# A chunk ring that grows during the kernel, and plain float32 products in pairs of column groups for the values and the down product

## The diff under test

The chunks go through a ring of 4 slots, to which 4 slots are added after the last keys, 4 after the local values and 2 after the inputs are weighed. The four steps of group 0 come first, and their keys are made with plain float32 products from chunks that aren't split. The values of group 0 are projected from the window (`local_values`) and then weighed; those of groups 1 and 2 are still weighed first and then projected, now with plain float32 products, two heads at a time in two column groups of TensorE (and four at a time for the halo rows). The value and down products of the feed-forward part are plain float32 products in two column groups as well, so their chunks aren't split. Queries, strided keys, local values, the output and the gate use three fp32r products throughout. VectorE rotates the queries after they are turned, and computes the taps and the hidden values; GpSimd makes the low parts of seven query chunks. The second layer norm works on 128 partitions by 512, with a small product that joins the two halves' statistics.

```diff
+def chunk_order():
+    order = [("k", 0)]
+    for i in range(LOCALS):
+        order += [("k", i + 1)] if i + 1 < LOCALS else []
+        order += [("q", i)]
+    for i in range(LOCALS, STEPS):
+        order += [("q", i), ("k", i)]
+    order += [("local", p) for p in range(PAIRS)]
+    order += [("v", u) for u in range(UNITS // 2)]
+    order += [("out", p) for p in range(PAIRS)]
     for c in range(UPS + LAG):
         order += [("gate", c), ("value", c)] if c < UPS else []
         order += [("down", c - LAG)] if c >= LAG else []
     return order
...
+SPLIT = [n for n, (what, c) in enumerate(ORDER) if what in ("q", "local", "out", "gate") or what == "k" and c >= LOCALS]
+SPLIT_AT = {n: m for m, n in enumerate(SPLIT)}
+def low_parts():
+    made, counts = [], {"dve": 0, "pool": 0}
+    for n in SPLIT:
+        what, c = ORDER[n]
+        by = "pool" if what == "q" and c > LOCALS else "dve"
+        counts[by] += 2
+        made.append((by, counts[by]))
+    return made
...
+RING, TURNED_SLOTS, NAT_SLOTS, LOCAL_SLOTS = 4, 4, 2, 4
...
+            def first_keys():
+                w = cols(slot(0))
+                for q in range(QUARTERS):
+                    pe.wait_ge(first_in[q], 32)
+                    for hh in range(2):
+                        for k in range(2 * q, 2 * q + 2):
+                            last = mm(local_key_bank(0)[:, hh, :], w[:, k, hh * E:(hh + 1) * E], xw[:, k, :],
+                                      start=k == 0, stop=k == KT - 1)
+                last.then_inc(k_ready, 1)
...
+            def local_values(p):
+                n = AT["local", p]
+                if p == 0:
+                    pe.wait_ge(k_terms, key_parts(STEPS - 1))
+                if p >= 2:
+                    pe.wait_ge(local_stored, p - 1)
+                high, low = (cols(t) for t in parts_of(n))
+                for first, count, c in ((ROWS, BACK, 0), (0, ROWS, CW)):
+                    o, ws = bank[0:count, LOCAL_BANK + p % 2, c:c + CW], slice(first, first + count)
+                    for k in range(KT):
+                        if c == 0 and k % 4 == 0:
+                            split_half(n, k // 4)
+                        mm(o, xwh[:, k, ws], high[:, k, :], start=k == 0, stop=False)
+                        mm(o, xwl[:, k, ws], high[:, k, :], start=False, stop=False)
+                        last = mm(o, xwh[:, k, ws], low[:, k, :], start=False, stop=k == KT - 1)
+                last.then_inc(local_ready, 1)
...
+            def own_out(h):
+                return bank[h % 2 * OWN:(h % 2 + 1) * OWN, OWN_BANK, h // 2 * E:(h // 2 + 1) * E]
+            def halo_out(h):
+                return bank[h % 4 * 32:h % 4 * 32 + HALO, HALO_BANK, h // 4 * E:(h // 4 + 1) * E]
+            def weigh_local():
+                pe.wait_ge(p_stored0, PAIRS)
+                pe.wait_ge(local_stored, PAIRS)
+                pe.wait_ge(masked, STEPS)
+                for v, pt in ((vloc[:, 0, :], pt_back), (vloc[0:ROWS, 1, :], pt_rows)):
+                    begins = pt is pt_back
+                    for h in range(H):
+                        mm(own_out(h), own_rows(pt[:, h, :, :]), v[:, h * E:(h + 1) * E], start=begins and h < 2, stop=False,
+                           skip_group_check=True)
+                    for h in range(H):
+                        mm(halo_out(h), halo_rows(pt[:, h, :, :]), v[:, h * E:(h + 1) * E], start=begins and h < 4, stop=False,
+                           skip_group_check=True)
...
             def values(s):
-                n = V0 + s // 2
-                pe.wait_ge(y_low, s + 1)
-                pe.wait_ge(low_ready, 2 * n + s % 2 + 1)
-                h3, l3 = rows(wh[n % SPLITS][:, :])[:, s % 2, :], rows(wl[n % SPLITS][:, :])[:, s % 2, :]
-                a, b = yh[s % 2], yl[s % 2]
+                n = AT["v", s // 2]
+                if s % 2 == 0:
+                    arrived(n)
+                pe.wait_ge(y_stored_act, s + 1)
+                pe.wait_ge(y_stored_dve, s + 1)
+                w = rows(slot(n))[:, s % 2, :]
                 for h in range(H):
-                    o, es_ = bank[0:ROWS, O_BANK + h // 4, (h % 4) * E:(h % 4 + 1) * E], slice(h * E, (h + 1) * E)
-                    mm(o, a[:, h, :], h3[:, es_], start=s == 0 and h % 4 == 0, stop=False, skip_group_check=True)
-                    mm(o, a[:, h, :], l3[:, es_], start=False, stop=False, skip_group_check=True)
-                    last = mm(o, b[:, h, :], h3[:, es_], start=False, stop=s == V_STEPS - 1, skip_group_check=True)
-                    if s == V_STEPS - 1 and h == H // 2 - 1:
-                        last.then_inc(o_half, 1)
+                    mm(own_out(h), own_rows(y[:, s % 2, h, :, :]), w[:, h * E:(h + 1) * E], start=False, stop=s == UNITS - 1,
+                       skip_group_check=True)
+                for h in range(H):
+                    last = mm(halo_out(h), halo_rows(y[:, s % 2, h, :, :]), w[:, h * E:(h + 1) * E], start=False,
+                              stop=s == UNITS - 1, skip_group_check=True)
                 last.then_inc(v_done, 1)
...
+            def value_up(c):
...
+                w = cols(slot(n))
+                for k in range(KT):
+                    for f in range(2):
+                        last = mm(bank[f * OWN:(f + 1) * OWN, VALUE_BANK + c % 2, 0:P], x1own[:, k, :], w[:, k, f * P:(f + 1) * P],
+                                  start=k == 0, stop=k == KT - 1)
...
+            def down(c):
+                n = AT["down", c]
+                pe.wait_ge(hidden_ready, c + 1)
+                w = rows(slot(n))
                 for f in range(2):
+                    if c == UPS - 1 and f == 0:
+                        pe.wait_ge(last_half_in, 16)
+                    elif f == 0 or c == UPS - 1:
+                        arrived(n)
                     for half in range(2):
+                        last = mm(bank[half * OWN:(half + 1) * OWN, F_BANK, :], hid[:, c % 2, f, :], w[:, f, half * S:(half + 1) * S],
+                                  start=c == 0 and f == 0, stop=c == UPS - 1 and f == 1)
+                last.then_inc(down_done if c < UPS - 1 else f_ready, 1)
...
             def rope_q(i):
+                dv.wait_ge(q_turned, i + 1)
+                if i == 0:
+                    dv.wait_ge(pads_ready, 1)
                 if i >= 2:
+                    dv.wait_ge(s_ready, i - 1)
+                q = bank[:, QT_BANK, 0:2 * ROWS].rearrange("p (h n) -> p h n", h=2)
+                cos, sin = (coretab[:, t:t + ROWS].rearrange("p (o n) -> p o n", o=1) for t in (T_COS, T_SIN))
+                by_cos, swapped = qt[:, i % 2, 0, :, :], qt[:, i % 2, 1, :, :]
+                tt(by_cos, q, cos.broadcast_to([P, 2, ROWS]), ALU.mult)
+                tt(swapped[HALF:, :, :], q[0:HALF, :, :], sin[0:HALF, :, :].broadcast_to([HALF, 2, ROWS]), ALU.mult)
+                tt(swapped[0:HALF, :, :], q[HALF:, :, :], sin[HALF:, :, :].broadcast_to([HALF, 2, ROWS]),
+                   ALU.mult).then_inc(q_terms, 1)
+                dv.wait_ge(q_terms, i + 1)
+                by_row = lambda t: t.rearrange("p h (j r) -> p h r j", r=RES)
+                tt(qpad[:, i % 2, :, :, 0:J], by_row(by_cos), by_row(swapped), ALU.add).then_inc(q_stored, 1)
...
+            def taps(c):
+                dv.wait_ge(up_turned, c + 1)
                 if c >= 2:
+                    dv.wait_ge(gated, c - 1)
+                g = [bank[:, FT_BANK + c % 2, f * ROWS:(f + 1) * ROWS] for f in range(2)]
+                new = CONV - 1
                 for f in range(2):
                     t = 2 * c + f
+                    ts_(cv[:, c % 2, f, :], g[f][:, HALO:], convp[:, new * FT + t:new * FT + t + 1],
+                        convp[:, CONV * FT + t:CONV * FT + t + 1], ALU.mult, ALU.add).then_inc(tap, 1)
+                for back in range(1, CONV):
                     for f in range(2):
+                        t, o = (new - back) * FT + 2 * c + f, cv[:, c % 2, f, :]
+                        dv.wait_ge(tap, 6 * c + 2 * (back - 1) + f + 1)
+                        stt(o, g[f][:, HALO - back:ROWS - back], convp[:, t:t + 1], o, ALU.mult, ALU.add).then_inc(tap, 1)
+            def hidden(c):
+                dv.wait_ge(gated, c + 1)
+                if c >= 2:
+                    dv.wait_ge(down_done, c - 1)
+                v = bank[:, FT_BANK + c % 2, 2 * ROWS:2 * ROWS + P].rearrange("p (f n) -> p f n", f=2)
+                tt(hid[:, c % 2, :, :], act[:, c % 2, :, :], v, ALU.mult).then_inc(hidden_ready, 1)
...
-            def sum_hidden(c):
-                pool.wait_ge(value_used, c + 1)
-                if c >= 2:
-                    pool.wait_ge(hidden_high, c - 1)
-                add(hid[:, c % 2, :, :], vs[:, c % 2, 0, :, :], vs[:, c % 2, 1, :, :], ALU.add).then_inc(hidden_ready, 1)
-            def hidden_lo(c):
-                pool.wait_ge(hidden_ready, c + 1)
-                pool.wait_ge(hidden_high, c + 1)
```

(171 more changed lines are left out.)

1071 lines of the change are left out of this document (451 added, 620 removed).

## The computation

```python
S, D, H, E, D_FF = 512, 1024, 8, 128, 2816        # float32 throughout, one layer
qkv = (x @ w_in).reshape(1, S, 3, 3, H, E)        # 3 groups of heads, each with q, k, v
q = rotary(qkv[:, :, :, 0], cos, sin) * E ** -0.5
k = rotary(qkv[:, :, :, 1], cos, sin)
v = qkv[:, :, :, 2]
for g, (window, dilation) in enumerate(((128, 1), (512, 4), (2048, 16))):
    o, lse = dilated_window_group(q[:, :, g], k[:, :, g], v[:, :, g], window, dilation)
w = softmax(stack(lses), axis=0)                  # the three groups are merged, head by head
x = layer_norm(alpha * x + (sum(w * outs) @ w_out))
gate, val = split(x @ w_up)                       # 2816 columns each
conv = conv_b + sum(conv_w[t] * gate[rows shifted by t - 2] for t in range(3))
x = layer_norm(alpha * x + (silu(conv) * val) @ w_down)
```

## Where the time went without the edit

| | before |
|---|---|
| time, median of 3 runs (lowest to highest) | 411.79 us (411.15 to 422.9) |
| span of the profiled execution | 409.6 us |
| TensorE busy | 348.0 us (85%) |
| VectorE busy | 289.8 us (71%) |
| ScalarE busy | 199.6 us (49%) |
| GpSimd busy | 147.2 us (36%) |
| chain of waits, by engine | PE 57%, POOL 17%, DVE 11%, ACT 5%, DMA 5%, issue 5% |
| `wl` on VectorE (135 halves of chunks) | 168.2 us |
| `wh` on ScalarE (133 halves of chunks) | 134.4 us |
| down product waiting for `hids` of GpSimd | 15.5 us, 9 times |
| read from HBM | 84.6 MB, 207 GB/s over the span |

### One profiled run, no edit

How to read it: one execution, slowest core, us unless ns; L and a number is a source line. 1 busy time by engine, 2 the same in 40 slices (tenths; PEclk the granted TensorE clock), 3 DMA queues, 4 the chain that set the end, 5 groups by cost and what they waited for, 6 DMA issues and landing times.

```text
span 409.6 us, 6241 instructions; the slowest of 8 cores (406.0 to 409.6 us)
## 1 busy us (share of the span) xinstructions
PE 348.0 (85%) x2456; PEld 297.3 (73%) x2456; DVE 289.8 (71%) x393; ACT 199.6 (49%) x323; POOL 147.2 (36%) x130
## 2 busy tenths in 40 slices
PE   0876979999999987999599999989898877779671
PEld 0775868787787877887378999976786666667550
DVE  2585798865985984965543699988886666666656
ACT  3461734241451451451233588867386666666531
POOL 0025842652252252244000000010246777777730
PEclk9995999999999996999679999999999899998966
DMA  7999356955145045330899997659599999910001
GB/s 182 348 331 333 121 203 182 317 203 206 31 175 205 14 193 206 87 119 0 266 324 341 334 345 274 220 175 323 180 297 326 334 346 350 358 45 2 0 1 26
DMA packets 12813, 85.26 MB, mean 208 GB/s; under 512 B 1624, under 2 KB 1820, under 8 KB 3184
## 3 DMA queue, kind: packets, MB, share of 16 engines
q1 hardware_dynamic: 12400, 83.75, 60.3%
q0 software_dynamic: 384, 1.11, 1.1%
HBM read 84.60 MB, written 0.26 MB: 207 GB/s over the span
## 4 chain that ended last, share of the span: by engine, by line
PE 57%; POOL 17%; DVE 11%; ACT 5%; DMA 5%; issue 5%; SPq 0%; DVEq 0%; ACTq 0%; POOLq 0%
PE bank L385 8%; PE bank L387 8%; PE bank L386 8%; POOL qrot L1155 6%; DMA raw_a<-in_w_qk 5%; DVE wl L924 4%; PE bank L518 4%; POOL cv L1204 4%; POOL hids L1228 3%; PE bank L535 3%; PE bank L537 3%; PE bank L536 3%; PE bank L570 3%; PE bank L663 3%; PE bank L608 3%
## 5 line engine op out<-in xcount | busy, mean ns | idle before, releaser
L924 DVE TENSOR_TENSOR wl<-raw_a,wh 128x1024 fp32r<-128x1024 f32 x70 | 89.2, 1327 | 12.9 <-ACT wh L723 8.6
L924 DVE TENSOR_TENSOR wl<-raw_b,wh 128x1024 fp32r<-128x1024 f32 x65 | 79.0, 1245 | 10.5 <-ACT wh L723 10.5
L723 ACT ACTIVATE wh<-raw_a 128x1024 fp32r<-128x1024 f32 x68 | 67.4, 1049 | 16.7 <-DMA raw_a<-in_w_qk 11.5
L723 ACT ACTIVATE wh<-raw_b 128x1024 fp32r<-128x1024 f32 x65 | 67.0, 1058 | 2.5 <-PE bank L570 2.5
L1160 POOL TENSOR_TENSOR krot<-krot 128x512 f32<-128x512 f32 (+1 forms) x23 | 29.4, 1279 | 89.7 <-DVE krot L968 89.7
L385 PE MATMUL bank<-xth,wh 128*128 128x512 f32 x128 | 51.4, 402 | 1.3 <-DVE krot L968 1.3
L387 PE MATMUL bank<-xth,wl 128*128 128x512 f32 x128 | 50.6, 395 | 0.0
L386 PE MATMUL bank<-xtl,wh 128*128 128x512 f32 x128 | 50.5, 395 | 0.0
L1155 POOL TENSOR_TENSOR qrot<-qrot 68x256 f32<-68x256 f32 x12 | 34.2, 2847 | 28.4 <-DVE qrot L952 28.4
L535 PE MATMUL bank<-wh,yh 128*68 128x128 f32 x192 | 39.5, 240 | 0.8 <-DVE yl L1042 0.7
L385 PE MATMUL bank<-wh,xwh 128*68 128x256 f32 x96 | 28.1, 293 | 13.0 <-DVE wl L924 13.0
(11 more groups left out here) (142 smaller groups left out, 842.3 us busy)
## 6 DMA issues: line engine op xcount, KB each, us to landing
raw_a<-in_w_qk SPq DMA_DIRECT2D x23, 1024.0 KB, 7.3
raw_b<-in_w_up SPq DMA_DIRECT2D x18, 1024.0 KB, 10.0
raw_b<-in_w_v SPq DMA_DIRECT2D x9, 1024.0 KB, 12.8
raw_b<-in_w_down SPq DMA_DIRECT2D x9, 1024.0 KB, 10.7
raw_a<-in_w_up SPq DMA_DIRECT2D x4, 1024.0 KB, 7.7
raw_a<-in_w_v SPq DMA_DIRECT2D x3, 1024.0 KB, 6.3
raw_a<-in_w_out SPq DMA_DIRECT2D x3, 1024.0 KB, 28.2
xnat<-in_xt SPq DMA_DIRECT2D x2, 1024.0 KB, 9.9
```

The source lines that it names most:

```text
L723: act_(wh[n % SPLITS][:, hs], raw(n)[:, hs], ACT.Copy).then_inc(high_ready, halves_done(n))
L924: tt(wl[n % SPLITS][:, hs], raw(n)[:, hs], wh[n % SPLITS][:, hs].bitcast(F32), ALU.subtract).then_inc(low_ready, halves_done(n))
```

## A guess before measuring

TensorE was taken to bound nearly every stage, with holes where it waits for the small engines. Savings of 19 (keys), 10 (values), 22 (feed-forward) and 4 us (norm) sum to 55: 411.8 - 55 = 357 us, range 341 to 378.

## Timing with the edit

The edit saved 10.3% of the run time.

The kernel after the change takes 369.2 us (median of 4 runs, 367.94 to 369.94), beside 411.56 us for the kernel before on the same chip: a ratio of 0.8971, 95% interval 0.8948 to 0.8995. That is 42.4 us less. Some executions, the 422.9 us of before among them, ran with the cores of one die at a lower clock; the ratios leave them out.

A forecast was written before the change was run, and what follows sets the result against it.

The forecast's parts named there:

- column groups side by side: In value, down and projection products: column groups run side by side, as eight plain products start within 0.3 us.
- the way to a slower kernel: Pairs of 64 columns don't overlap: about 2 us more a step, 3.5 us a round, about 425 us; slower 0.03.
- The feed-forward term: Feed-forward stage: without GpSimd's chain a round falls from 8.7 to 6.7 us, 22 us less over eleven.
- the last term: End of the kernel: the last 20 us hold 8.7 us of TensorE work; the joined norm saves 4 us.
- transfers to be the next limit: Feed-forward stage: transfers, at 173 GB/s against 318 earlier, have room but become the next limit.
- The value term: Value stage: sixteen steps save 8 us, projecting the local values directly saves 2 us, together 10 us.
- the price of a value step: Value stage: a step costs TensorE about 1.3 us instead of 1.85 us for 24 triple products at 77 ns.
- The key term: Key stage: earlier strided keys, one local step of about 9 us behind them, steps 0.5 us shorter: 19 us less.
- the start of the strided keys: Key stage: strided keys start from about 50 us instead of 56.45 us.

## Looking back

### Why the prediction was right, and where its terms were off

**The main cause of the 42.4 us.** The feed-forward stage gave 30.6 us of them. In it the value and down products no longer need split chunks, which leaves VectorE with 20 subtractions of low parts instead of 54 (24.2 instead of 65.1 us) and ScalarE with 28.0 us of work instead of 67.0, and GpSimd's chain of taps, sum and split (70.6 us busy) went. TensorE's idle time fell from 19.7 to 1.0 us, and its busy time from 89.5 to 77.5 us. Of these 12 us some 5.5 are its own work, 0.5 us a round; an estimate from the granted clock of the stage (0.92 before, 0.97 after) puts the other 6 down to the clock. So about 25 of the 30.6 us came with the work that the small engines lost.

Neither part of that work does it alone: with the chain alone put back the kernel took 2.9 us more, with a split load alone 15.9 us more, with both 37.2 us more, and then the down product waited 27.6 us for GpSimd, as it had for 15.5 us before. In that last run TensorE had the products of the kernel after and was still busy 85.2 us in the stage, at a clock of 0.92. Ten subtractions more were put back than had gone, 12 us of VectorE, which fits the 37.2 being more than the 30.6 us of the stage; no run put back exactly what had gone. That the two feed each other has a visible side: the same 80 instructions of GpSimd took 44.4 us with the chain alone and 69.3 us with the splits beside it, and its first tap operation never took over 399 ns and then up to 2468 ns. How much of the surplus is this, and how much is the hidden product standing behind subtractions in VectorE's own queue, was not separated. The Trainium skill, "SBUF — State Buffer", section "Who interferes with whom", says that a VectorE `tensor_tensor` with both inputs in SBUF contends with GpSimd's reads, and that the order of issue decides which of the two blocks; the 399 and 2468 ns agree with that.

**The condition: column groups side by side.** The prediction took eight plain products starting within 0.3 us as proof that column groups overlap, and named their not overlapping as the way to a slower kernel, at about 425 us. Both held in direction: with all products sent to one column group the kernel took 446.1 us, 76 us more than with pairs and 8% more than the kernel before. Eight plain products of 128 columns took 1.89 us in one column group and 1.02 us in pairs. Paired, they cost TensorE about what the split products did: in a round without waits the value products take 1.8 us and took 2.0, the down products 1.8 and 1.9, and the gate, split throughout now, 2.9 and 3.1; the whole round takes 6.8 us (323.2 to 330.0) and took 7.3 (348.1 to 355.4). "TensorEngine Tiling (Array Packing)" of the Trainium skill, section "Theoretical Speedup", gives up to 2 times where the small dimension is at most 64; the 1.89 and 1.02 us agree, at 1.85 times.

**The feed-forward term** was forecast at 22 us, by rounds of 8.7 falling to 6.7 us once GpSimd's chain is gone, and gave 30.6. The wait that it named is the one that went, but its cause was half of the story: the chain alone costs 2.9 us, and the split chunks, which the term doesn't mention, had to go with it. The size was off as well. A round fell from 9.9 us (108.5 over eleven) to 7.1 us. The forecast took the stage to end at 390 us, where its last down product starts at 400.7 us, so the old round was read too short. For the same reason the last term, 4 us for the joined second norm, had nothing to draw on: what looked like 20 us of tail was 9, and it stayed 8.8 us. The forecast also expected transfers to be the next limit. The DMA engines were busy all the time from 291 to 341 us (a share of 1.00), but TensorE was idle for only 1.0 us of the stage, so TensorE is the limit there.

**The value term**, forecast at 10 us, gave 4.7, and not where it was looked for. The forecast had sixteen steps of groups 1 and 2 give 8 us and the direct projection of group 0's values 2 us. A step took 2.47 us before and takes 2.70 us after, so the sixteen cost 3.7 us more. The step that failed is the price of a value step. 77 ns was the mean over all instructions of a stretch, the slower weighing products among them; the 24 split products take 1.58 us, not 1.85. The new ones take 1.57 us (1.02 for the own rows in pairs, 0.55 for the halo rows in fours), not the 1.3 forecast, and the weighing ahead of them takes 1.12 us where it took 0.89. It takes 1.12 us in a single column group too; why was not tested. What is left of the stage is group 0's: 40.6 us before and 32.2 after, 8.4 us less. Part of this is the clock: before, the granted clock was 0.81 from 193.8 to 230 us, with two pauses of 2.0 and 2.2 us in it, and after, it was 0.95 from 183.1 to 216 us. An estimate from these clocks gives about 5 of the 8.4 us.

**The key term**, forecast at 19 us, gave 10.5. The step that failed is the start of the strided keys, at 63.7 us and not at 50. TensorE stood idle there for 5.15 us until a chunk was split, and the products behind it ran at a granted clock of 0.50 from 54.5 to 60 us. This is not the order of one split: with it moved ahead the kernel took the same time within the interval, since the chunk landed only at 43.2 us, and VectorE's two subtractions took 6.68 us instead of 2.36 beside GpSimd's subtraction of the inputs. So transfers and the small engines both hold this stretch. What held is the rest. From their start to the last strided key it took 119.4 us instead of 137.1, 17.7 less, where the forecast had 13 (a local step of 9 us moved ahead, and eight times 0.5). Part of that surplus is again the clock, which was 0.66 from 156 to 166 us before. The distances between scores that had stood behind GpSimd's query addition, 15.6 and 16.4 us, fell to 14.9 and 15.7 us; those without that wait were 14.9 in both kernels.

**What the forecast left out** is the 4.1 us lost between the last value product and the first gate product. The output projection begins 1.5 us later behind the last value product (two pauses of 0.7 and 1.3 us), takes 1.5 us longer (granted clock 0.73 from 262 to 268 us), and the first gate product comes 1.1 us later behind it: it is a split product now and waits for the low part of its input, where a plain product started at once. The kernel before showed a clock of 1.00 throughout this stretch. The first gate products, already in the feed-forward stage, then ran at 0.50 of full speed, 1.2 GHz, from 281 to 284 us; ahead of the norm's transposes TensorE had stood idle for 4.6 us. Putting back the spare products that the kernel before had ahead of the norm's transposes gave 0.9 us, which the intervals don't separate, and left the clock at 0.57 from 281 to 284 us.

**Luck in the sum.** The key, value and norm terms and the 4.1 us left out made the forecast 22 us too fast, and the feed-forward term made it 9 us too slow. Had that term come out at its 22 us with the other errors as they were, the time would have been 378 us, the upper end of the range. That 369.2 us lies well inside rests on errors that cancelled in part; that the kernel got faster doesn't. The growth of the ring and the split of the whole gate were tested in no run, so what they give or cost by themselves stays open.

### What to carry to other kernels

When an engine's work is split into high and low parts only so that a cheaper product can be used, count the splitting on the small engines too: plain products in two column groups cost TensorE about the same here, and some 25 of the 31 us in the feed-forward stage came from what the small engines no longer had to do. When no engine of a loop is busy all the time (9.9 us a round, with 8.1 us on TensorE, 6.8 on VectorE and 6.4 on GpSimd), look for a chain that visits them in turn, and take out hops and load together, since each alone gave back much less. Price a product by the distance between the starts of its own kind, never by a mean over a stretch, and check a stage's gain against the step that should have given it: here the steps got longer while the stage got shorter.

### What the runs showed of the hardware that was not expected

- A VectorE subtraction of 128x1024 from SBUF takes 1222 ns on average in the group of `wl` made from the later slots, when GpSimd is nearly idle, and 1655 ns in the group made from the ring, most of which falls in the key stage, when GpSimd works too, and a pair of them took 6.68 us under GpSimd's subtraction of the inputs. The same subtraction takes 2941 ns on GpSimd.
- Sixteen spare products (3.7 us, granted clock 1.00 from 275 to 281 us) put off a fall of the clock to after 281.4 us, in the middle of busy gate products, and did not prevent it (0.57 from 281 to 284 us).
- The eight halo products of a value step (4 stationary columns each) took 0.55 us in four column groups and 1.84 us in one: 3.3 times.
- Two engines slow each other: the same 80 small GpSimd instructions took 44.4 us beside 20 subtractions on VectorE and 69.3 us beside 64, and 44 of these took 1348 ns each instead of 1221 without the GpSimd work.
- Eight weighing instructions (128 rows, 136 columns) took 0.89 us, up to the start of the next product, ahead of split products and 1.12 us ahead of plain ones on 64 stationary columns, at a granted clock of 1.00 in both kernels.
